# Norm behind the mixer by halves of the tokens: output projection finished for tokens 0 to 127 first, first feed-forward tile in two token halves

**Trace summary.** The page is one execution under the profiler, slowest core; times in us unless marked ns, Lnnn a source line. Parts: engine busy times, 40 slices in busy tenths (PEclk is TensorE's granted clock), DMA queues, the critical chain, the costliest instruction groups (busy, mean ns, idle before and its releaser), DMA issues.

```text
span 1183.7 us, 21354 instructions
## 1 busy us (share of the span) xinstructions
PE 1165.2 (98%) x7010; PEld 1000.8 (85%) x7010; DVE 625.3 (53%) x1633; ACT 741.3 (63%) x1439; POOL 871.4 (74%) x373
## 2 busy tenths in 40 slices
PE   8999999999999999999999999999999999999997
PEld 7998899878888888878888888888798887888886
DVE  5668768556555566456655565294371325323234
ACT  7777677566766667757766666765466446545553
POOL 5846644378988887637988889888787474988883
PEclk9999999999999999999999999999999999999999
DMA  7578522246755555514655554565455343655550
GB/s 289 195 148 206 172 84 89 72 160 216 251 188 194 181 193 181 174 65 157 218 185 194 187 186 167 190 211 198 159 178 211 110 144 112 224 182 192 186 170 36
DMA packets 61352, 202.85 MB, mean 171 GB/s; under 512 B 6480, under 2 KB 13008, under 8 KB 61152
## 3 DMA queue, kind: packets, MB, share of 16 engines
q1 hardware_dynamic: 53712, 193.51, 47.8%
q10 hardware_dynamic: 7568, 8.39, 3.7%
HBM read 197.68 MB, written 4.19 MB: 171 GB/s over the span
## 4 chain that ended last, share of the span: by engine, by line
PE 74%; issue 12%; POOL 10%; DVE 2%; ACT 1%; DMA 1%; SPq 0%; POOLq 0%; ACTq 0%; DVEq 0%
PE bank L183 13%; PE bank L185 12%; PE bank L184 12%; POOL wlo L167 10%; PE solve L192 9%; PE bank L192 9%; PE solve L193 5%; PE bank L193 4%; PE solve L191 1%; PE bank L191 1%; DMA raw<-in_stream 1%; PE solve L190 1%; PE bank L190 1%; PE bank L1513 1%; PE bank L1536 1%
## 5 line engine op out<-in xcount | busy, mean ns | idle before, releaser
L167 POOL TENSOR_TENSOR wlo<-raw,whi 128x1024 fp32r<-128x1024 f32 x362 | 862.5, 2409 | 283.3 <-ACT whi L163 283.3
L163 ACT ACTIVATE whi<-raw 128x1024 fp32r<-128x1024 f32 x362 | 380.9, 1057 | 136.2 <-PE bank L185 131.8
L183 PE MATMUL bank<-whi,xpair 128*128 128x512 f32 (+2 forms) x456 | 178.6, 392 | 1.3 <-POOL wlo L167 0.7
L185 PE MATMUL bank<-whi,xpair 128*128 128x512 f32 (+2 forms) x456 | 173.9, 381 | 0.0
L184 PE MATMUL bank<-wlo,xpair 128*128 128x512 f32 (+2 forms) x456 | 173.8, 381 | 0.0
L192 PE MATMUL bank<-xpair,whi 128*128 128x512 f32 x462 | 166.3, 399 | 1.0 <-DVE xpair L329 1.0
L192 PE MATMUL solve<-xpair,whi 128*128 128x512 f32 x462 | 165.9, 398 | 0.0
L193 PE MATMUL bank<-xpair,wlo 128*128 128x256 f32 x462 | 129.6, 281 | 0.0
L193 PE MATMUL solve<-xpair,wlo 128*128 128x256 f32 x462 | 129.6, 280 | 0.0
L183 PE MATMUL bank<-xpair,whi 128*128 128x256 f32 (+1 forms) x408 | 120.1, 294 | 0.5 <-DVE xpair L2381 0.5
L184 PE MATMUL bank<-xpair,whi 128*128 128x256 f32 (+1 forms) x408 | 115.2, 282 | 0.0
(11 more groups left out here) (439 smaller groups left out, 1996.2 us busy)
## 6 DMA issues: line engine op xcount, KB each, us to landing
raw<-in_stream SPq DMA_DIRECT2D x363, 512.0 KB, 3.5
band_scratch<-band ACTq DMA_DIRECT2D x1, 3072.0 KB, 36.8
area<-band_scratch ACTq DMA_DIRECT2D x2, 1024.0 KB, 9.4
scr<-in_row_b_gate ACTq DMA_DIRECT2D x1, 1024.0 KB, 5.5
out<-resid SPq DMA_DIRECT2D x4, 256.0 KB, 2.0
tab<-in_tabs SPq DMA_DIRECT2D x1, 640.0 KB, 9.6
resid<-in_x SPq DMA_DIRECT2D x1, 512.0 KB, 3.8
resid<-in_x SPq DMA_DIRECT2D x2, 256.0 KB, 5.3
```

What stands on the lines that cost most here:

```text
L163: act.activation(whi[:, n.s, :], raw[:, n.s, :], ACT.Copy).then_inc(hi_ready, 1)
L167: pool.tensor_tensor(wlo[:, n.s, :], raw[:, n.s, :], whi[:, n.s, :].bitcast(F32), ALU.subtract).then_inc(lo_ready, 1)
L183: nc.tensor.matmul(out_ap, a_hi, b_hi, start=start, stop=False)
L185: return nc.tensor.matmul(out_ap, a_lo, b_hi, start=False, stop=stop)
```

**Old kernel.**

| quantity | value |
|---|---|
| time, median of 3 runs | 1185.77 us (1185.65 to 1185.85) |
| the profiled execution's own time | 1185.69 us |
| its span in the profile | 1183.7 us |
| TensorE busy (share of the span) | 1165.2 us (98%) |
| VectorE, ScalarE, GpSimd busy | 625.3, 741.3, 871.4 us |
| granted TensorE clock, mean | 0.999 |
| from 981.5 to 988.0 us: TensorE, VectorE, ScalarE busy | 6.50, 6.05, 2.46 us |
| from 988.0 to 1000.0 us: TensorE, VectorE, ScalarE busy | 10.57, 7.75, 6.92 us |

**Task.**

```python
mixed = (g_a * y_a + g_b * y_b) @ w_out[l]              # 256x1024 @ 1024x1024
x = x + rms_norm(mixed, post_mix_norm[l])
h = rms_norm(x, pre_ffn_norm[l])
f = (jax.nn.silu(h @ w_ffn_gate[l]) * (h @ w_ffn_up[l])) @ w_ffn_down[l]
x = x + rms_norm(f, post_ffn_norm[l])
```

**Modification.** The last part of the projection is reordered, so that both banks of tokens 0 to 127 end while those of tokens 128 to 255 still lack six slices. The norm's root, the weighting, the residual addition, the transposes and the splits are done by halves of the tokens. The first feed-forward tile is made in two halves of the tokens, with six small products between them, and the products of `keep_clock` behind the projection are gone. Two pairs of transposed columns go to banks 0 and 1 in place of 0 and 2, and some refills of the ring stand elsewhere in ScalarE's order.

```diff
-WARM, POST_WAIT = 3, 28
+WARM = 3
 def unit(k, i=0):
...
             _i += 1
         def turn_bank(key, pair):
-            return ps[pair if key == "gla" else (6, 7, 0, 2)[pair] if key in ("ffn0", "ffn1", "ffn2") else (6, 7, 4, 5)[pair] if key in RAW else 4 + pair]
+            return ps[pair if key == "gla" else (6, 7, 0, 1)[pair] if key == "ffn2" else (6, 7, 0, 2)[pair] if key in ("ffn0", "ffn1") else (6, 7, 4, 5)[pair] if key in RAW else 4 + pair]
         def weight_of(name, k):
             return 1.0 if name is None else colv(name, k % 2 if name == "gla_norm" else k)
...
                     mm = pe.transpose(turn_bank(key, pair)[:, c:c + P], resid[:, t, k * P:k * P + P], ident)
             mm.then_inc(TR.turned, 1)
+        def half_turn(pe, t, pair):
+            pe.wait_ge(RS.added, 4 * RAW["ffn2"] + 2 * t + (2 if pair > 1 else 1))
+            for k in (2 * pair, 2 * pair + 1):
+                c = k % 2 * SEQ + t * P
+                mm = pe.transpose(turn_bank("ffn2", pair)[:, c:c + P], resid[:, t, k * P:k * P + P], ident)
+            mm.then_inc(TR.turned, 1)
+        def half_of_turned(t, k):
+            c = k % 2 * SEQ + t * P
+            return turn_bank("ffn2", k // 2)[:, c:c + P]
+        def half_hi(act, t, k):
+            act.wait_ge(TR.turned, TB["ffn2"].turned + 4 * t + k // 2 + 1)
+            act.activation(xhi[:, k, t * P:t * P + P], half_of_turned(t, k), ACT.Copy, scale=weight_of("pre_ffn", k)).then_inc(TR.hi, 1)
+        def half_lo(dve, t, k):
+            own = slice(t * P, t * P + P)
+            dve.wait_ge(TR.hi, TB["ffn2"].split + 8 * t + (k | 1) + 1)
+            dve.scalar_tensor_tensor(xlo[:, k, own], half_of_turned(t, k), weight_of("pre_ffn", k), xhi[:, k, own].bitcast(F32),
+                                     ALU.mult, ALU.subtract).then_inc(TR.lo, 1)
+        def half_both(pe, n, bank, t, k):
+            pe.wait_ge(TR.lo, TB["ffn2"].split + 8 * t + k + 1)
+            pe.wait_ge(lo_ready, n.u + 1)
+            w, own, last = slice(k * P, k * P + P), slice(t * P, t * P + P), t == 1 and k == KD - 1
+            pe.matmul(bank[:].rearrange("p (c t x) -> p c t x", c=2, t=NT)[:, :, t, :], whi[:, n.s, w],
+                      xpair[:, k, :].rearrange("p (c t x) -> p c t x", c=2, t=NT)[:, :, t, :], start=t == 0 and k == 0, stop=False)
+            return pe.matmul(bank[:, own], wlo[:, n.s, w], xhi[:, k, own], start=False, stop=last)
+        def halves_still(pe, units, outs):
+            for k in range(KD):
+                for n, o in zip(units, outs):
+                    half_both(pe, n, o, 0, k)
+            for _ in range(6):
+                pe.matmul(ps[1][:, 0:P], ident, ident, start=True, stop=True)
+            half_turn(pe, 1, 0)
+            half_turn(pe, 1, 1)
+            for k in range(KD):
+                if k == 2:
+                    half_turn(pe, 1, 2)
+                    half_turn(pe, 1, 3)
+                for n, o in zip(units, outs):
+                    mm = half_both(pe, n, o, 1, k)
+                    if k == KD - 1:
+                        mm.then_inc(unit_done, 1)
+        def half_root_dve(dve, key, t, pad):
+            b, y, w, tmp = 8 * NORMS[key], root_of(key)[:, t:t + 1], pad[:, 0:1], pad[:, 1:2]
+            dve.wait_ge(squares, 4 * NORMS[key] + 2 * t + 2)
+            dve_link(dve.tensor_scalar(w, stat[:, b + t:b + t + 1], stat[:, b + 2 + t:b + 3 + t], -0.5 / D, ALU.add, ALU.mult))
+            dve_link(dve.tensor_scalar(w, w, -0.5 * EPS, None, ALU.add))
+            dve_link(dve.tensor_scalar(y.bitcast(I32), w.bitcast(I32), -0.5,
+                                       float(0x5F3759DF - 0x400000 - 0x40000000), ALU.mult, ALU.add))
+            for _ in range(3):
+                dve_link(dve.scalar_tensor_tensor(tmp, w, y, y, ALU.mult, ALU.mult))
+                dve_link(dve.scalar_tensor_tensor(y, tmp, 1.5, y, ALU.add, ALU.mult))
         def last_two_still(pe, units, slots, ah, al, order=BANKS, next_key=None):
...
                     mm.then_inc(RS.bank, 1)
         def two_still(pe, key, units, outs):
-            if key == "ffn2":
-                turn_pair(pe, key, 0)
-                turn_pair(pe, key, 1)
-            else:
-                pe.wait_ge(RS.added, 4 * RAW[key] + 3)
+            pe.wait_ge(RS.added, 4 * RAW[key] + 3)
             for k in range(KD):
                 if k in (2, 3):
                     turn_pair(pe, key, k)
...
                 p = j % 4
                 tokens_still(pe, ffn_unit(f, j, i, "down"), ACC, [0], 512, fhi[:, p:p + 1, :], flo[:, p:p + 1, :], first, False)
-            two_still(pe, key, [ffn_unit(f, 0, 0, what) for what in ("gate", "val")],
-                      [ffn_bank(0, 0), ffn_bank(0, 1)])
+            first_tile = [ffn_unit(f, 0, 0, what) for what in ("gate", "val")], [ffn_bank(0, 0), ffn_bank(0, 1)]
+            if key == "ffn2":
+                halves_still(pe, *first_tile)
+            else:
+                two_still(pe, key, *first_tile)
             up(1, 0, lambda: bcast_root(pe, key, key, ps[1]))
             up(2, 0)
             pe.wait_ge(RS.copied, RAW[key] + 1)
...
                 half_still(pe, unit(BASE["omla"] + k), 1, 8 + k, False, k == KD - 1).then_inc(unit_done, 1)
                 if k == 5:
                     turn_mixed(0)
-            for k in range(4):
+            def w2(k, t, h):
+                n, tok, w = unit(BASE["w2"] + k), slice(t * P, t * P + P), slice(h * 512, h * 512 + 512)
+                pe.wait_ge(lo_ready, n.u + 1)
                 pe.wait_ge(TR.lo, split_of("mixed")(k))
-                half_still(pe, unit(BASE["w2"] + k), 0, k, k == 0)
+                return three(ACC[t][h], xhi[:, k, tok], xlo[:, k, tok], whi[:, n.s, w], wlo[:, n.s, w], k == 0, k == KD - 1)
+            for k, t in ((0, 0), (0, 1), (1, 0), (1, 1), (2, 0), (3, 0)):
+                w2(k, t, 0)
             turn_mixed(1)
-            for k in range(4):
-                half_still(pe, unit(BASE["w2"] + k), 1, k, k == 0).then_inc(unit_done, 1)
+            w2(0, 0, 1)
+            w2(0, 1, 1).then_inc(unit_done, 1)
+            w2(1, 0, 1)
+            w2(1, 1, 1).then_inc(unit_done, 1)
+            for k in (2, 3):
+                w2(k, 0, 1)
             for k in range(4, KD):
-                pe.wait_ge(TR.lo, split_of("mixed")(k))
-                tokens_still(pe, unit(BASE["w2"] + k), ACC, [k], 512, xhi, xlo, False, k == KD - 1,
-                             k == KD - 1, RS.bank if k == KD - 1 else None)
-            keep_clock(pe, ps[7], POST_WAIT)
+                for h in range(2):
+                    mm = w2(k, 0, h)
+                    if k == KD - 1:
+                        mm.then_inc(RS.bank, 1)
+            for k in range(2, KD):
+                mm = w2(k, 1, 0)
+                if k == KD - 1:
+                    mm.then_inc(RS.bank, 1)
+                w2(k, 1, 1).then_inc(unit_done, 1)
+                if k in (5, 6):
+                    half_turn(pe, 0, 2 * k - 10)
+                    half_turn(pe, 0, 2 * k - 9)
             ffn_pe(pe, 2, False)
         def block2_act(act):
...
                         hi_of(act, "mixed", 0, i)
             for i in range(4, KD):
                 hi_of(act, "mixed", 0, i)
-            for k in range(KD - 1):
-                refill(act, BASE["w2"] + k)
-            for n, (t, h, cols) in enumerate(BANKS):
+            def mixed_square(n):
+                t, h, cols = HALVES[n]
                 if n < 3:
                     act.wait_ge(RS.bank, 3 * RAW["ffn2"] + n + 1)
                 else:
                     act.wait_ge(unit_done, BASE["ffn2"])
-                square(act, "post_mix", n, ACC[t][h], junk[:, t, cols])
-            raw_act(act, "ffn2", "ffn2", BASE["ffn2"] - 1)
+                b, c = 8 * NORMS["post_mix"], 2 * h + t
+                act.activation(junk[:, t, cols], ACC[t][h], ACT.Square, accum_out=stat[:, b + c:b + c + 1]).then_inc(squares, 1)
+            def added_square(n):
+                t, h, cols = HALVES[n]
+                act.wait_ge(RS.added, 4 * RAW["ffn2"] + n + 1)
+                b, c = 8 * NORMS["ffn2"], 2 * h + t
+                act.activation(scr[:, t, cols], resid[:, t, cols], ACT.Square, accum_out=stat[:, b + c:b + c + 1]).then_inc(squares, 1)
+            refill(act, BASE["w2"])
+            refill(act, BASE["w2"] + 1)
+            mixed_square(0)
+            mixed_square(1)
+            for k in (2, 3, 4):
+                refill(act, BASE["w2"] + k)
+            for k in range(KD):
+                half_hi(act, 0, k)
+                if k == 5:
+                    mixed_square(2)
+            mixed_square(3)
+            refill(act, BASE["w2"] + 5)
+            added_square(0)
+            added_square(1)
+            for k in range(KD):
+                half_hi(act, 1, k)
+            added_square(2)
+            added_square(3)
+            for k in (6, 7):
+                refill(act, BASE["w2"] + k)
             copy_root(act, "ffn2", ps[1][:, 0:SEQ])
```

(36 more changed lines are left out.)

**After the run.** Change in run time: -0.16%.

| | before | after |
|---|---|---|
| time, median | 1185.72 us (20 runs, 1185.55 to 1185.97) | 1183.76 us (20 runs, 1183.57 to 1184.42) |
| ratio to before | | 0.9984 (95% interval 0.9977 to 0.999) |
| span of the profiled execution | 1183.7 us | 1181.7 us |
| its own time | 1185.69 us | 1183.78 us |
| TensorE busy | 1165.2 us | 1162.5 us |

The kernel is 1.96 us, or 0.16%, faster. By the busy times of stretches TensorE is busy for all of the 151.5 us from 998.5 to 1150 us in both kernels, so the point to compare is the last stop ahead of that, the spreading of the second root over the partitions. It starts at 995.69 us; before it started at 997.65. The difference is 1.96 us as well.

What follows compares the result with a forecast made beforehand. TensorE's wait for the norm chain was taken as the bound: about 8 us less waiting, against transposes, a longer tile, small products and the second chain. Between 1.6 us won and 0.3 lost, about 1 us was taken: 1184.8 us, range 1182.4 to 1187.0.

Steps and rivals of the forecast that it cites:

- that class: Outcome class for the whole kernel: time within 0.2% of before, chance 0.63; faster by over 0.2% had 0.23, slower 0.14.
- TensorE waits for a chain of small steps: Between projection and first feed-forward tile: TensorE waits on ScalarE and VectorE, some 8 us without useful work.
- What is won there lasts to the end: After the first tile: TensorE has no holes from 1000 us on, so time won should last.
- The second half's chain: Ahead of the second tile: squares, root, additions, turning and splitting remain, with another 2.7 us of root to wait for.
- The eight transposes ahead of the projection's end: At the projection's end: eight transposes move ahead of it, a cost of about 1 us.
- The tile grows by 2 to 5 us: First feed-forward tile: 16 pairs become 32, each 128-column product taking between 0.12 and 0.22 us.
- a dear product: First tile: a 128-column product at 0.22 us, putting the second root at 997.9, 0.3 us lost.
- the cheap product: First tile: a 128-column product at 0.12 us, putting the second root at 996, 1.6 us won.
- The other side: First tile and second chain: products at 0.22 us or more, longer chain and waits lose 3 us; slower had chance 0.14.

**Why the prediction was right on the outcome, and which of its terms was mis-sized.**

The kernel went from 1185.72 to 1183.76 us. The main cause: the root of the second norm, for which TensorE stops two slices into the second feed-forward tile, is spread over the partitions from 995.69 us on instead of from 997.65, 1.96 us earlier, and TensorE then runs without a stop to 1150 us in both kernels. The root is earlier because the chain in front of it works by halves of the tokens. From the projection's last product to the last residual addition it takes 6.38 us instead of 7.84, and from there to the start of the root 4.18 us instead of 5.62, as the last transposes follow that addition by 1.36 us and no longer by 3.11; against that the projection ends 0.92 us later.

The prediction was 1184.8 us, within 0.2% of before as likeliest. The change is 0.16% with an interval that reaches 0.23%, so that class was hit near its edge, in part by luck; the about 1 us of gain that was forecast is half of what was measured.

**TensorE waits for a chain of small steps, and some 8 us of it hold no useful work.** This held. With the norm by halves the first tile starts at 982.63 us instead of 989.77, 7.14 us earlier.

**What is won there lasts to the end.** Held: 1.96 us at the spreading are 1.96 us of time. In two further kernels the time also moved with the spreading: with the last transposes issued two slices earlier it started 1.37 us earlier, and the time fell by 1.44 us; with the first tile left whole it started 0.42 us later, and the time rose by 0.47 us.

**The second half's chain (its norm, additions, transposes and splits) remains, and the second tile waits for its root.** Held, and it is why 7.14 us opened ahead of the tile brought only 1.96. The root was forecast at 996 us if the tile's products of 128 columns are cheap; it was spread at 995.69, behind 1.25 us of idle time on TensorE. When the spreading was moved four slices later, so that those slices fill the wait, the kernel took 1182.42 us, 1.34 us less: the wait was time. When the six small products between the tile's halves were left out, 1.4 us of TensorE's work, it took 1183.89 us, the same: that work stood in front of another wait.

**The eight transposes ahead of the projection's end cost about 1 us.** Held: the projection's last product starts at 982.39 instead of 981.47, 0.92 us.

**The tile grows by 2 to 5 us, with a product of 128 columns at 0.12 to 0.22 us; between a root at 996 and one at 997.9 I take about 1 us won.** This is the term that was mis-sized: the forecast was drawn towards a dear product that the trace doesn't show. A pair of products, 256 and 128 columns, starts every 0.23 us, so the tile's 32 pairs take 7.4 us where 16 pairs of 0.35 took 5.6: 1.8 us more, just under the range's low end. The weight loads of the kernel after show what paces a pair (same columns, the engine being TensorE's loader):

```profile
982.75 0.19 PEld L451 LDWEIGHTS bank<-xpair,whi 128*128 128x128 f32 x1
982.86 0.19 PEld L453 LDWEIGHTS bank<-xpair,wlo 128*128 128x128 f32 x1
982.98 0.19 PEld L451 LDWEIGHTS bank<-xpair,whi 128*128 128x128 f32 x1
983.09 0.19 PEld L453 LDWEIGHTS bank<-xpair,wlo 128*128 128x128 f32 x1
```

The loads start 0.11 to 0.12 us apart without a break, two to a pair. The product of 128 columns starts 0.17 us behind the one ahead of it, and the next product follows 0.06 us behind its start (982.74 to 982.80); the pair as a whole takes the time of its two loads. In the kernel before, with pairs of 512 and 256 columns, the loads start 0.12 and 0.23 us apart by turns (993.09, 993.21, 993.44), so there they did not set the pace. A product of 128 columns thus counts as about 0.115 us, the cheap end.

The Trainium skill, "TensorE: Matmul & The Clock Gate", section "LDWEIGHTS (loading the stationary operand)", gives a load's time in ns as its columns divided by 1.2; an estimate from that for 128 columns is 107 ns. The trace's spacing of 0.11 to 0.12 us agrees with it, while a single load's record lasts 0.19 us and overlaps the next. The Trainium skill, same page, section "Back-to-back issue gap", says that in a stream of products that each bring their weights the spacing is set by both operations. The traces agree: 0.23 us for the pair paced by its loads, 0.35 us for the pair with more columns and the same two loads.

With the cheap product alone the forecast's sum was 1.6 us won, against 1.96 measured; the about 1 us of the forecast came from going about a third of the way towards the dear one, for which the sum was 0.3 us lost.

**The other side: dear products, the longer chain and waits at both turns (the places where TensorE transposes) give 1188.8 us.** Of the three only the waits occurred: 0.89 us behind the first transposes of tokens 128 to 255, while the second ones were followed by no idle time, and 1.25 us ahead of the spreading. They are what is left of a larger wait, not an addition to it. The chain from the last addition to the second root became 1.44 us shorter, not longer.

What the prediction didn't separate is which part of the change earns. With the first tile left whole and useless products in the place of its first half, the kernel still took 1184.23 us: 1.47 us of the gain remain with the norm, transposes and splits by halves (and the moved refills and banks, which no run separates), and about 0.47 come with the split tile. The forecast listed the transposes as a step of the chain and didn't ask where they stand in TensorE's order, though issuing the last ones two slices sooner was worth another 1.44 us. And in the kernel before, with two of the seven clock-keeping products left out, the transposes began 0.38 us earlier and the spreading at the same 997.65 us, so taking those two off TensorE's way earned nothing.

**What to carry to other kernels.**

When a serial chain of norm, split and norm stands behind a matmul stage, splitting it by halves of the tokens may hide only part of it: here the first half's chain was hidden and the second's stayed. Find the next point at which TensorE stops for the chain (here the spread root) and count the gain there, not at the first product that starts earlier. Work that stood in a hole ahead of that point cost nothing here and earned nothing when 1.4 us of it were taken away; issuing the chain's own transposes sooner, or needing its result later, earned 1.4 and 1.3 us by moving a few lines.

**What the runs showed of the hardware.**

The first tile's products have float32 operands that were rounded beforehand, and each brings its own weights. Pairs of 256 and 128 columns came every 0.23 us, paced by two weight loads of about 0.115 us, while pairs of 512 and 256 columns came every 0.35 us: half the columns took two thirds of the time.

Short stretches without products went with a lower mean clock in some executions only. The kernel before with two of its seven clock-keeping products left out has 4.45 us of them instead of 6.17 us and then 1.18 us of idle time. Five of its eleven executions kept a mean granted clock of 0.998 and the time of before; six had a mean of 0.995 to 0.997 and took 0.8 to 3.4 us more than the median before. Of thirty executions of the unchanged kernel before beside it, one had a clock below 0.998. In the kernel after without its six small products, with 1.01 us of idle time in their place, it was four of eleven; with them, none of twenty. The profiled executions of these kernels were at 0.998 or above, so no trace shows where the clock was lower.
